# A hybrid decoder layer on eight cores: history weights scaled by VectorE, rows of x loaded as their places come free, sums of pairs in the gate

**Profile.** One profiled execution on the slowest core, in us unless ns is written; L12 is line 12 of the kernel. 1 busy time (PEld: TensorE's weight loads), 2 busy tenths in 40 slices (PEclk: granted clock), 3 DMA queues, 4 the chain that ended last, 5 costly groups with the idle time before them and its releaser, 6 DMA issues.

```text
span 1650.2 us, 27410 instructions; the slowest of 8 cores (1641.9 to 1650.2 us)
## 1 busy us (share of the span) xinstructions
PE 1582.7 (96%) x8460; PEld 763.3 (46%) x8460; DVE 1222.5 (74%) x3538; ACT 613.3 (37%) x824; POOL 312.4 (19%) x483
## 2 busy tenths in 40 slices
PE   2999999999999999999999999999999999999995
PEld 0444454554456556544444444444444444444442
DVE  6976878988666477554689887777777777677887
ACT  5774644545441334452544400242004410144122
POOL 2000046776000045127100000000000000000100
PEclk9999999999999999999999999999999999999998
DMA  9943455655771846665624555545555554555835
GB/s 166 179 90 65 70 90 114 131 101 112 128 119 37 146 96 134 90 181 113 107 52 81 87 90 90 89 80 89 88 90 90 84 87 87 90 90 83 146 54 204
DMA packets 46333, 169.87 MB, mean 103 GB/s; under 512 B 5840, under 2 KB 7248, under 8 KB 41200
## 3 DMA queue, kind: packets, MB, share of 16 engines
q0 software_dynamic: 30016, 125.93, 47.4%
q1 hardware_dynamic: 16176, 42.18, 8.3%
HBM read 274.35 MB, written 17.56 MB: 177 GB/s over the span
## 4 chain that ended last, share of the span: by engine, by line
PE 88%; DVE 7%; ACT 2%; DMA 2%; issue 2%; DVEq 0%; SPq 0%; POOL 0%; ACTq 0%; POOLq 0%
PE PA L1064 22%; PE PA L744 22%; PE PB L1064 21%; PE PA L788 5%; PE PA L947 4%; PE PA L750 3%; PE PA L921 2%; PE PB L650 2%; DVE arena L1454 1%; PE PA L1104 1%; PE PA L1096 1%; DMA arena<-slabs 1%; PE PB L947 1%; PE PB L871 1%; DVE arena L2100 1%
## 5 line engine op out<-in xcount | busy, mean ns | idle before, releaser
L1064 PE MATMUL PA<-arena 128*128 128x512 bf16 x1792 | 394.8, 379 | 3.6 <-DMA arena<-slabs 2.0
L744 PE MATMUL PA<-arena 128*128 128x512 bf16 x1680 | 378.9, 379 | 1.3 <-ACT arena L1182 1.3
L1064 PE MATMUL PB<-arena 128*128 128x512 bf16 x1664 | 366.4, 380 | 0.7 <-DVE arena L1989 0.7
L1064 PEld LDWEIGHTS PA<-arena 128*128 128x128 bf16 x1792 | 175.1, 98 | 216.1 <-issue 6.9
L1628 DVE SCALAR_TENSOR_TENSOR arena<-PB,arena 128x128 bf16<-128x128 f32 x896 | 195.9, 285 | 80.8 <-PE PB L650 80.6
L1064 PEld LDWEIGHTS PB<-arena 128*128 128x128 bf16 x1664 | 163.1, 98 | 198.5 <-issue 3.6
L744 PEld LDWEIGHTS PA<-arena 128*128 128x128 bf16 x1680 | 159.7, 98 | 178.2 <-issue 1.8
L2019 DVE TENSOR_TENSOR arena<-arena,PA 128x512 f32<-128x512 f32 x184 | 118.9, 681 | 32.5 <-PE PA L1064 27.1
L1378 ACT ACTIVATE arena<-PA 128x512 f32<-128x512 f32 x16 | 9.3, 583 | 290.9 <-PE PA L1064 290.9
L788 PE MATMUL PA<-arena 128*128 128x512 bf16 x512 | 115.7, 379 | 0.0
L2019 DVE TENSOR_TENSOR arena<-arena,PB 128x512 f32<-128x512 f32 x136 | 88.5, 682 | 32.2 <-PE PB L1064 32.0
(11 more groups left out here) (268 smaller groups left out, 1932.0 us busy)
## 6 DMA issues: line engine op xcount, KB each, us to landing
arena<-slabs POOLq DMA_DIRECT2D x146, 512.0 KB, 5.3
arena<-xp POOLq DMA_DIRECT2D x30, 1024.0 KB, 10.9
arena<-w_uv POOLq DMA_DIRECT2D x4, 2048.0 KB, 17.8
arena<-xT SPq DMA_DIRECT2D x16, 512.0 KB, 13.7
yT<-arena SPq DMA_DIRECT2D x32, 256.0 KB, 3.0
tab<-arena SPq DMA_DIRECT2D x8, 768.0 KB, 11.3
arena<-tab SPq DMA_DIRECT2D x8, 768.0 KB, 5.7
arena<-w_hist POOLq DMA_DIRECT2D x4, 1024.0 KB, 32.9
```

The lines of the kernel that those rows point to most:

```text
L744: i = e.matmul(bank[2 * (k % 2) + h], lhsT=xr[n % 4][:, 256 * kk + 128 * cc:256 * kk + 128 * cc + 128], rhs=Wssm[:, kk, 512 * h:512 * h + ...
L1064: o = e.matmul(bank_of(u, m), lhsT=w_[:, i, :], rhs=X[:, i, :], start=(first and i == 0), stop=(i == 7), skip_group_check=not first)
```

**Old kernel.**

| what | value |
|---|---|
| time, median of 3 | 1653.98 us (1653.55 to 1655.54) |
| profiled execution, its time and span | 1651.73 us, 1650.2 us |
| TensorE busy | 1582.7 us, 96% of the span |
| VectorE, ScalarE, GpSimd busy | 74%, 37%, 19% |
| TensorE's waits: the start (L688 for ScalarE L1195) | 24.5 us, once |
| history stage: L650 for VectorE L1628, near 137 us | 2.0 us, once |
| MLP start: L955 for VectorE L1936 | 3.3 us, 4 times |
| chain of waits, TensorE's share | 88% |

**Computes.**

```python
h = rmsnorm(x, norm_mix_g); z = h @ w_in            # 2048 -> [ssm 1024 | u 1024 | v 1024]
a_bar = exp(lam * dt); b_bar = ((a_bar - 1) / lam) * B
states = scan(a_bar, u * b_bar)                      # diagonal complex state, 64 groups x 64
y = gelu((states @ C).real + d * u)
y_ssm = y * sigmoid(y @ glu_w + glu_b)               # the gate
y_sgu = gelu(z_u) * (tril(W) @ layernorm(gelu(z_v)) + b)
x = x + concat(rmsnorm(y_ssm), rmsnorm(y_sgu)) @ w_out
x = x + relu(rmsnorm(x) @ w_up) ** 2 @ w_down        # 2048 -> 8192 -> 2048
return rmsnorm(x, norm_final_g)
```

**Patch.**

- `Wssm` rows are scaled by VectorE alone (`wscale`), at new places in its program; the last quarter of the weights is loaded and used in two pieces, and of the last two rows TensorE does the first tile's both steps before the next tile's.
- Tiles 7, 8, 10, 11 and 12 (`PART`) get one addition on VectorE, and TensorE sums 8 blocks, not 16. One tree moves ahead of `wt(9)`; the square of tile 30 moves before eviction 55.
- The rows of x are loaded in a new order, each after the wait that frees its own place, instead of all after five waits; `NP`, and with it the order of the output projection, follows.
- In the gate VectorE adds the squares of two groups, and TensorE sums 8 pairs instead of 16 groups.
- The reload of two weight blocks for the end moves from unit 58 to unit 61.

```diff
@@ -23,7 +23,7 @@
-NP = [6, 7, 8, 9, 10, 11, 0, 1, 2, 3, 4, 5, 12, 13, 14, 15]
+NP = [4, 5, 10, 12, 13, 14, 15, 6, 7, 8, 9, 11, 0, 1, 2, 3]
@@ -269,8 +269,8 @@
         s_Bb, s_WT, s_WB, s_u = S("Bbar"), S("WT"), S("WB"), S("u")
-        s_w, s_x01 = [S("w%d" % i) for i in range(4)], [S("x01_%d" % i) for i in range(4)]
-        s_wsd, s_wsV = S("wsd"), S("wsdV")
+        s_w, s_x01 = [S("w%d" % i) for i in range(5)], [S("x01_%d" % i) for i in range(4)]
+        s_wsV, s_gq = S("w_scaled"), S("gsq_added")
         s_xr = [S("xr%d" % i) for i in range(4)]
@@ -279,8 +279,10 @@
         NWT = 16
+        WPIECES = ((0, 0, 4), (1, 4, 8), (2, 8, 12), (3, 12, 14), (4, 14, 16))
         EM = [(v, i) for b in range(3) for v in ("LT" if b else "TL") for i in range(3 * b, 3 * b + 3)]
-        DIRECT = (1, 7, 8, 10, 11, 12)
+        DIRECT = (1,)
+        PART = (7, 8, 10, 11, 12)
         KC = 3
@@ -401,12 +403,19 @@
-            e.wait_ge(s_Y, 16)
-            e.wait_ge(s_gm, 16)
-            e.wait_ge(s_zp, 16)
-            e.wait_ge(s_mxe, 16)
-            e.wait_ge(s_gss, 16)
             for i, n in enumerate(NP):
+                if n == 4:
+                    e.wait_ge(s_Y, 16)
+                elif n == 10:
+                    e.wait_ge(s_zp, 16)
+                elif 12 <= n < 16:
+                    e.wait_ge(s_gl, 4 * (n - 11))
+                elif n == 6:
+                    e.wait_ge(s_gm, 16)
+                elif n == 8:
+                    e.wait_ge(s_gss, 8)
+                elif n == 11:
+                    e.wait_ge(s_mxe, 16)
                 e.dma_start(out=x1T[:, n, :], in_=xT_d[n * 128:(n + 1) * 128, :]).then_inc(s_x1[i // 4], 16)
@@ -427,7 +436,9 @@
                     e.dma_start(out=xr[n][:, 1024 * j:1024 * j + 1024], in_=xp_d[n, :, 1024 * j:1024 * j + 1024]).then_inc(s_x01[j], 16)
-                e.dma_start(out=Wssm[:, 4 * j:4 * j + 4, :], in_=wh_d[:, 4096 * j:4096 * j + 4096].rearrange("p (k c) -> p k c", k=4)).then_inc(s_w[j], 16)
+                for piece_, k0, k1 in WPIECES:
+                    if k0 // 4 == j:
+                        e.dma_start(out=Wssm[:, k0:k1, :], in_=wh_d[:, 1024 * k0:1024 * k1].rearrange("p (k c) -> p k c", k=k1 - k0)).then_inc(s_w[piece_], 16)
                 if j == 0:
@@ -606,7 +617,7 @@
                     raw_second(u + 2)
-                if u == 58:
+                if u == 61:
                     for p in range(2):
@@ -620,7 +631,7 @@
                     e.wait_ge(s_rcA, n)
-                last = 16 if n == 0 or n in DIRECT else 1
+                last = 16 if n < 2 else 8 if n in PART else 1
                 for cc in range(2):
@@ -729,11 +740,17 @@
                         for kk in range(4 * j, 4 * j + 4):
-                            if j < 2:
-                                e.wait_ge(s_wsd, kk + 1)
-                            else:
-                                e.wait_ge(s_wsV, kk - 7)
-                            slices((kk,), (0, 1) if j == 0 else (0, 1, 2, 3))
+                            if j < 3:
+                                e.wait_ge(s_wsV, kk + 1)
+                                slices((kk,), (0, 1) if j == 0 else (0, 1, 2, 3))
+                            elif kk < 14:
+                                e.wait_ge(s_wsV, kk + 1)
+                                slices((kk,), (0, 1, 2, 3))
+                            elif kk == 14:
+                                for c2 in range(4):
+                                    for k_ in range(14, 16):
+                                        e.wait_ge(s_wsV, k_ + 1)
+                                        slices((k_,), (c2,))
                 if k < KC:
@@ -901,8 +918,8 @@
                 m, h = divmod(ng, 2)
-                e.wait_ge(s_gs, ng + 1)
-                e.matmul(bank[6 + h], lhsT=ones_bf[:], rhs=sqg[ng % 4], start=(m == 0), stop=(m == 7)).then_inc(s_gss, 1)
+                e.wait_ge(s_gq, 2 * (m // 2) + h + 1)
+                e.matmul(bank[6 + h], lhsT=ones_bf[:], rhs=sqg[ng % 4], start=(m == 1), stop=(m == 7)).then_inc(s_gss, 1)
@@ -920,8 +937,8 @@
                     i.then_inc(s_gl, 1)
-                    if ng >= 3:
-                        gsum(ng - 3)
+                    if ng >= 6 and (ng - 4) % 4 >= 2:
+                        gsum(ng - 4)
                 for cg in range(2):
@@ -982,11 +999,8 @@
                 group(j // 4, t, lambda k, j=j: slab16[j // 4][:, (j // 2) % 2, k, :], mssm, (lambda k, t=t: e.wait_ge(s_gm, 2 * k + t + 1)) if j < 2 else None)
-                if j == 0:
-                    gsum(13)
-                    gsum(14)
-                if j == 1:
-                    gsum(15)
+                if j < 2:
+                    gsum(14 + j)
                 if 16 <= j < 24:
@@ -1182,11 +1196,6 @@
-            def wscale(j):
-                e.wait_ge(s_w[j], 16)
-                for k in range(4 * j, 4 * j + 4):
-                    e.activation(out=Wssm[:, k, :], in_=Wssm[:, k, :], func=AF.Copy, scale=g_mix[:, k:k + 1]).then_inc(s_wsd, 1)
-
             e.wait_ge(s_sV, 3)
@@ -1202,13 +1211,10 @@
-            e.wait_ge(s_cols, 16)
             squares01(0)
-            wscale(0)
             for i in range(3):
...
             squares01(1)
-            wscale(1)
             for i in range(3):
@@ -1240,6 +1246,8 @@
                 for k in (2 * n, 2 * n + 1):
+                    if k == 55:
+                        square(30)
                     evict(k)
@@ -1267,7 +1275,6 @@
-            square(30)
             square(31)
@@ -1317,7 +1324,8 @@
                 if ng >= 4:
-                    e.wait_ge(s_gss, ng - 3)
+                    m, h = divmod(ng - 4, 2)
+                    e.wait_ge(s_gss if m % 2 else s_gq, 2 * (m // 2) + h + 1)
                 e.activation(out=sqg[ng % 4], in_=gy[ng % 2], func=AF.Square).then_inc(s_gs, 1)
@@ -1332,7 +1340,7 @@
             for t in range(2):
-                e.wait_ge(s_gss, 15 + t)
+                e.wait_ge(s_gss, 7 + t)
                 e.activation(out=r2[:, 512 * t:512 * t + 512], in_=bank[6 + t], func=AF.Ln, scale=1.0 / 1024, bias=eps_c[:]).then_inc(s_rsA, 1)
@@ -1463,6 +1471,13 @@
+            def wscale(j):
+
+                _, k0, k1 = WPIECES[j]
+                e.wait_ge(s_w[j], 16)
+                for k in range(k0, k1):
+                    e.tensor_scalar(out=Wssm[:, k, :], in0=Wssm[:, k, :], scalar1=g_mix[:, k:k + 1], scalar2=None, op0=ALU.mult).then_inc(s_wsV, 1)
+
             e.memset(ones_bf[:], 1.0)
@@ -1505,7 +1520,8 @@
             split(tG, midT, RT)
-
+            e.wait_ge(s_cols, 16)
+            wscale(0)
             e.wait_ge(s_sA, 4)
@@ -1552,6 +1568,7 @@
             tt(t1, BR, bc(cr), ALU.mult)
+            wscale(1)
             tt(t2, BI, bc(ci), ALU.mult)
@@ -1588,9 +1605,9 @@
                 e.wait_ge(s_sq, n + 1)
-                for w in (2048, 1024, 512, 256):
+                for w in (2048,) if n in PART else (2048, 1024, 512, 256):
                     i = e.tensor_tensor(out=sq_[:, 0:w], in0=sq_[:, 0:w], in1=sq_[:, w:2 * w], op=ALU.add)
-                    if w > 256:
+                    if w > 256 and n not in PART:
                         V(i)
@@ -1648,24 +1665,19 @@
-            def wscaleV(j):
-
-                e.wait_ge(s_w[j], 16)
-                for k in range(4 * j, 4 * j + 4):
-                    e.tensor_scalar(out=Wssm[:, k, :], in0=Wssm[:, k, :], scalar1=g_mix[:, k:k + 1], scalar2=None, op0=ALU.mult).then_inc(s_wsV, 1)
-
             wt(0)
             wt(1)
-            e.wait_ge(s_cols, 16)
-            wscaleV(2)
+            wscale(2)
             for i in range(3):
...
             wt(3)
-            wscaleV(3)
-            for i in range(4, 10):
+            wscale(3)
+            wscale(4)
+            for i in range(4, 9):
                 wt(i)
             tree(2)
+            wt(9)
             wt(10)
@@ -1836,6 +1848,11 @@
+            def pair(ng):
+
+                e.wait_ge(s_gs, ng + 1)
+                e.tensor_tensor(out=sqg[ng % 4], in0=sqg[(ng - 2) % 4], in1=sqg[ng % 4], op=ALU.add).then_inc(s_gq, 1)
+
             for ng in range(16):
@@ -1853,6 +1870,9 @@
                                                op0=ALU.add, op1=ALU.mult).then_inc(s_mxe, 1)
+                if ng >= 3 and (ng - 1) % 4 >= 2:
+                    pair(ng - 1)
+            pair(15)
             for G in range(32):
```

**After the run.** The edit saved 0.78% of the run time.

The changed kernel takes 1640.89 us, median of six executions; the kernel before, on the same chip, 1653.61 us. In some executions of either kernel the cores of one die had a lower granted clock (once here, 1952 us at 0.81 to 0.82), and every other figure of this document leaves such executions out: 1640.39 to 1641.20 us for the changed kernel. The ratio is 0.9922, 95% interval [0.9908, 0.9936]: 12.7 us, 0.78% less. The profiled execution took 1640.56 us; its spans are 1636.2 to 1639.0 us on the eight cores, where before they were 1641.9 to 1650.2.

What follows compares the result with a forecast made beforehand. TensorE, busy for 96% of the span, was taken as the bound, so removed TensorE work and waits count: 7.5 + 3.5 + 1.7 = 12.7 us less, 1641.3 us. Predicted 1641.5 us, range 1636.5 to 1647.5.

Steps and rivals of the forecast that it cites:

- The projection: Output projection: late rows of x delay GpSimd, the `tmpP` buffers fill, TensorE stands; 8.8 us read, 7.5 us counted as gain.
- The reload: Last units: weights queue behind the reload at unit 58, nothing queues behind it at unit 61; 3.5 us less.
- The gate: Gate: TensorE loses 8 matmuls of 0.215 us; 1.7 us less.
- History: Five history tiles lose 16 short matmuls each, 1.9 us, about spent again by VectorE's additions near 137 us.
- The start: Start: TensorE begins 2 us earlier, VectorE sets the pace, finer last piece gives 1.3 us back; counted as nothing.

**Why the prediction was right, and where it was not.**

**The main cause is as forecast, and it is two parts, not five.** With only the early rows of x and the later reload put into the kernel before, it took 1641.8 us beside 1652.8 (ratio 0.9934 [0.9920, 0.9949]); the whole change gives 0.9922 [0.9908, 0.9936]. Everything else in the diff comes to 1 or 2 us, which these intervals do not tell from nothing. The forecast of 1641.5 us met 1640.9, in part by luck: on core 5 its term for the reload was 0.6 us small, what the gate gained was mostly lost again in the projection, and four stages that it counted at nothing moved by 0.2 to 1.7 us, which left 0.5 us of them in sum.

**The projection: right, in mechanism and size.** The step was that the rows of x, all requested late, hold up GpSimd, the four buffers between VectorE and GpSimd fill, and TensorE stands. The prediction counted 7.5 us of the 8.8 us that it read as waits and half-speed matmuls behind them. On core 5, the slowest before, the stretch from the projection's first matmul to the first transpose product fell from 37.3 to 31.4 us and the stretch behind it from 90.8 to 89.2: 7.5 us. With the rows put back behind the old waits, the first stretch was 37.7 us at the median of the cores, where the changed kernel has 31.4 and the kernel before 36.9. GpSimd's first addition is at 721.04 us in the changed kernel (core 2), 0.8 us after VectorE's first product, where it was at 730.61 (core 5).

The prediction held 1.3 us back because one scaling on VectorE had taken 5 us and might again. It did not: each takes 0.5 us now. All eight cores with the rows late, in the kernel before and again with the rows put back, have one scaling of 5.0 to 5.1 us and six of 0.89; with the rows early no scaling on any core of six kernels is above 0.52 us. In the kernel before, on core 5, the long one overlaps a row of GpSimd's additions without gaps (736.07 to 741.01 us, then one more from 741.55), and it ends at 743.12, behind them. The Trainium skill (SBUF — State Buffer, in "SBUF: two separate sides") says that VectorE's faster modes and GpSimd share one pair of ports as an exclusive lock, held for a whole instruction, the loser blocked. The trace agrees, with 5.05 us under gapless additions and 0.48 to 0.51 us where GpSimd leaves gaps; and the loser here waited through more than one instruction of the other. So the late rows did harm twice: they stopped TensorE, and they made GpSimd a competitor that gives no turn.

**The reload: right in mechanism, the term mis-sized.** The step was that weights queue behind the reload at unit 58, and that at unit 61 nothing does. The prediction took 3.5 us from the wait of core 5 and the slow matmuls behind it, though it put them at 1.97 and about 2 us, 4.0 together. On that core the MLP's stretch fell from 756.0 to 751.9 us, 4.1. But the term belongs to the other cores as well, and it grows when the rows are early: with the reload put back at unit 58 in the changed kernel, all eight cores waited 0.6 to 4.1 us for weights, the stretch was 4.3 us longer at the median, and the kernel took 1647.5 us. With the early rows alone the kernel took 1648.6 us beside 1651.8, as the MLP's stretch grew by 2.2 us and the granted clock was 0.81 in part of the projection. Without the early rows but with the later reload and all the rest it took 1649.9 us beside 1651.8, in a single execution, of which almost 3 us lie in the u and v products of its two slowest cores, for a reason that is not known. Early rows or late reload without the other gave 2 to 4.5 us, and both together 11. The two gains are not a sum of independent terms; the reload took back part of what the rows gave. One reason would be that the cores now come to the reload together: the reload's issue spreads over 6.8 us before (1543.9 to 1550.7 us) and over 2.9 us with it put back in the changed kernel, each core counted from its own first instruction. That was argued, and not tried, and the kernel before with only the later reload was not run.

**The gate: the step that failed.** The prediction said that the gate loses 8 matmuls of 0.215 us, 1.7 us of the sum. The gate did become 1.5 us shorter, 33.9 to 32.4. But the last pair must be added by VectorE, which has two products of 0.7 us ahead of it, and TensorE waits 1.32 us for it behind the projection's first group. With the single sums put back the kernel took 1640.7 us, the same, with a gate of 33.9 us and a projection stretch of 30.1 instead of 31.4. The step looked at the matmuls removed, and not at who delivers the last operand. The total stayed right because the projection, without this wait, gives 1.4 us more than was counted: 37.3 to 30.1 us, and 1.7 behind it, are the full 8.9. That the 1.3 us held back there for VectorE's scaling match the 1.3 us lost here is luck.

**History: the reason was right, the balance a little off.** The prediction had five tiles saving 1.9 us of short matmuls, spent again by VectorE's additions near 137 us. TensorE's wait there grew from 2.0 to 3.1 us on every core, as the 1.2 us of one addition says. Not foreseen: before, the clock fell behind this wait on four of eight cores, and now on all eight. On core 5 the history takes 1.4 us more, at the median 0.5.

**The start: right in its sum, not in its detail.** Nothing was counted, and the first history tile starts 0.2 us later on core 5, 0.7 at the median. TensorE does begin about 2.5 us earlier (at 24.2 to 25.7 us on the eight cores, 26.5 to 28.1 before) and the new last steps cut the wait for ScalarE from 1.3 to 0.3 us, but the last pieces are no earlier. The prediction put VectorE's scaling of them slightly later, and at the median of the cores it starts at 56.8 us instead of 55.9; on core 5, which the prediction read, at 56.43 instead of 56.80. TensorE waits 1.5 to 2.0 us for it on every core. That wait is new only on core 5, where it was 0.4 us: the other seven cores had 1.6 to 2.0 us in the kernel before. But the clock falls to half behind this wait on six cores now, and did on three.

**What no step had:** the own tokens' stretch fell from 50.9 to 49.3 us at the median. TensorE's wait of 1.3 to 1.4 us in it is unchanged, but the 16 matmuls behind it took 5.14 us before, on core 5, and take 3.62 us now, at full clock. With only the early rows and the later reload the stretch stayed at 50.9 us, and with the single sums put back in the gate, or the old start, it is 49.3 as in the changed kernel. So this comes with the edits to the history's sums of squares; which of them was not tried. It about pays for the start and the history.

**What to carry to other kernels.**

Where a large load waits for several places to come free, let each row wait for its own place, and use the rows in the order in which they come free; their consumer then also has no backlog to work off against its neighbours. After such a gain, look at the next point where transfers queue: here a reload took back part of it, and only both changes together gave the 11 us. Read every core before a wait is priced: here core 5, the slowest, was the exception at the start. When work is moved from TensorE to another engine, count the wait for the last result, not only the matmuls saved.

**What the runs showed of the hardware that was not expected.**

**The same wait costs the clock on one core and not on the next.** In the kernel before, all eight cores wait 2.0 us near 137 us. Core 2, then core 0, 130 to 146 us (us, then busy time of TensorE, its weight loads, VectorE, ScalarE and GpSimd, then the granted clock, the DMA engines' busy share, GB/s):

```profile
130.00:146.00 16.00, 14.01 (x81) 6.86 (x80) 13.41 (x95) 5.08 (x4) 0.00 (x0) 1.00 0.40 83
```

```profile
130.00:146.00 16.00, 13.95 (x72) 6.58 (x72) 11.31 (x81) 5.94 (x4) 0.53 (x1) 0.89 0.23 56
```

Core 2 keeps a granted clock of 1.00 (2.4 GHz); on core 0 it falls to 1.2 GHz for a part, 0.89 on average, and its history takes 419.6 us instead of 417.9. The cores split four and four. With the 3.1 us wait of the changed kernel all eight show 0.89. So a stage's length takes one of two values about 1.7 us apart, and most of the 8.3 us between the cores' spans before (1641.9 to 1650.2) is made of such falls and of the waits at the rows and the reload. The Trainium skill (TensorE: Matmul & The Clock Gate, "What's actually happening") says that the unit which watches TensorE's activity runs freely and is not reset by the kernel, so that the point of a change varies; by that rule, which cores pay is chance. The four and four fit it and do not prove it: the wait of 1.3 us ahead of the own tokens' matmuls costs the clock on six of eight cores in the kernel before and on none in the changed kernel, which chance alone would hardly do.

**A third level.** In four of the eight profiled executions the granted clock was 0.81 for 4 to 15 us at a time, mostly in the projection. They are the four that ran on one chip: the changed kernel with the rows, the reload or the start put back, and the kernel before with only the early rows. The others, of the kernel before, of the changed kernel and of two experiments on another chip, show none, so the chip may be a part of the cause. With the start put back, core 0 (columns as above), where TensorE is busy all the time:

```profile
735.00:739.00 4.00, 4.00 (x17) 1.69 (x16) 2.17 (x4) 0.00 (x0) 2.93 (x4) 0.81 0.99 217
```

There matmuls start 0.263 us apart instead of 0.216, and the projection's stretch is 34.1 us instead of 31.4. With the start or the reload put back all eight cores show it there: the stretch is 34.1 us on cores 0 to 3 and 32.8 on cores 4 to 7. With the early rows alone cores share it in pairs: 32.7 us on cores 0 and 1, 30.1 on cores 2 and 3, 31.7 on 4 and 5, 31.5 on 6 and 7. The Trainium skill (TensorE: Matmul & The Clock Gate, "Seeing it yourself") describes a current limit that takes a whole die to 13/16, 81%, and holds it while the load of dense matmuls lasts. The level agrees. In these profiles the rest does not: two cores of a die could be spared, and the clock was back at 1.00 within the projection, with the load unchanged. What starts it was not tried.
